# Woven state updates, a fourth expert buffer, and a new feature order in the expert weights

## The diff under test

- The state products of head h are done during the next projection, one part behind each of its tiles: four pairs of sequences behind tiles 0 to 3, the prompt state behind tile 4, the key rows of head h + 2 behind tile 5. They use the two banks of the head's numerator in place of the ring of three accumulation banks.
- A pair is sequences b and b + 4. The masked keys `wkm` hold both at once, and each product reads 32 partitions (sequence b from rows 0 to 31, b + 4 from rows 32 to 63) in place of 64.
- `cbuf` is stored and loaded in two halves with a semaphore each. The short convolution's first tap goes to ScalarE and all three taps are done tile by tile.
- `qk(h + 2)` comes before the head's sums and the next scores.
- The expert ring has four buffers. The fourth lies where `hT` and the projection ring were, so its first load waits for the last fill of the embedding product.
- w_down is laid out with rows 2p and 2p + 1 on partition p (one run of 8 KB), which were rows p and 128 + p (two runs of 4 KB). So the gate/up product takes every second feature as its moving columns.

```diff
-RING = 3
+RING = 4
+PAIR = (0, 2, 1, 3)
...
-        oT = at("oT", [P, KD, T], plan["cbuf"][0])
+        oT = at("oT", [P, KD, T], plan["qT"][0])
...
-        wkm = new("wkm", [NS, NB, DH])
+        wkm = new("wkm", [NS, 4, DH])
...
+        egu[3] = at("egu3", [P, 2, KD, FE], plan["hT"][0])
+        ed[3] = at("ed3", [P, 2, D], plan["egu3"][1])
...
-        b_gu = (bank[6], bank[7], bank[6])
+        b_gu = (bank[6], bank[7], bank[6], bank[7])
...
             def load_d(e, s, signal):
-                sp.dma_start(ed[s][:, :, :], row(w_d, e).rearrange("a (k p) c -> p (a k) c", p=P)).then_inc(signal, 16)
+                sp.dma_start(ed[s][:, :, :], row(w_d, e).rearrange("a (p k) c -> p (a k) c", p=P)).then_inc(signal, 16)
...
             for e in range(RING):
+                if e == RING - 1:
+                    sp.wait_ge(acc_full, index[("pp", KD - 1)] + 1)
                 load_gu(e, slot(e), gu_landed[slot(e)])
                 load_d(e, slot(e), d_landed[slot(e)])
...
-            def states(h):
-
-                pe.wait_ge(wk_ready, h + 1)
-                for b in range(NB):
-                    def mms(bk):
-                        for d in range(2):
-                            last = pe.matmul(bk[:, d * DH:(d + 1) * DH], wkm[:, b, d:DH:2], vn[0:NS, 2, h * DH:(h + 1) * DH], start=True, stop=True)
-                        return last
-                    fill(("C", h, b), mms)
+            def c_pair(h, i):
+
+                if i == 0:
+                    pe.wait_ge(wk_ready, h + 1)
+                    pe.wait_ge(hm_ready, h + 1)
+                else:
+                    pe.wait_ge(c_taken, NB * h + 2 * i)
+                b = PAIR[i]
+                for d in range(2):
+                    for r in range(2):
+                        q = slice(32 * r, 32 * r + 32)
+                        last = pe.matmul(b_num[r][:, d * DH:(d + 1) * DH], wkm[q, b, d:DH:2], vn[q, 2, h * DH:(h + 1) * DH], start=True, stop=True)
+                last.then_inc(c_full, 1)
...
             for h in range(H):
-                linear(MID[h][0], h_hi, h_lo, tiles=range(KD - 1))
+                linear(MID[h][0], h_hi, h_lo, tiles=range(KD - 1), after=state_part(h - 1))
                 pv(h)
                 linear(MID[h][0], h_hi, h_lo, tiles=(KD - 1,))
-                states(h)
+                if h + 2 < H:
+                    qk(h + 2)
                 head_sums(h)
                 if h + 1 < H:
                     scores(h + 1)
-                if h + 2 < H:
-                    qk(h + 2)
-            linear("o", h_hi, h_lo)
+            linear("o", h_hi, h_lo, after=state_part(H - 1))
...
                 for k in range(KD):
                     for j in range(2):
-                        last = pe.matmul(b_gu[s][j * CAP:(j + 1) * CAP, 0:FE], xb[:, s, k, :], egu[s][:, :, k, j * P:(j + 1) * P],
+                        last = pe.matmul(b_gu[s][j * CAP:(j + 1) * CAP, 0:FE], xb[:, s, k, :], egu[s][:, :, k, j:FE:2],
                                          start=(k == 0), stop=(k == KD - 1))
...
+            def first_tap(m):
+
+                act.wait_ge(cxe_ready, m + 1)
+                act.activation(uT[:, m, :], cxe[:, m, 0:UE - 2], ACT.Copy, scale=cols[:, m, R_SCW:R_SCW + 1]).then_inc(u_first, 1)
...
+            def new_states(h, m):
+
+                if h >= 0 and m < 4:
+                    dve.wait_ge(c_full, 4 * h + m + 1)
+                    for r in range(2):
+                        b = 4 * r + PAIR[m]
+                        c = cbuf[:, b, :, :].rearrange("p d e -> p (d e)")
+                        dve.scalar_tensor_tensor(c, c, wint[:, h % 2, b * TS + TS - 1:b * TS + TS], b_num[r][:, :], ALU.mult, ALU.add).then_inc(c_taken, 1)
```

More of the change, by code:

```diff
@@ L186, in hybrid_step @@
         ed = [None] * RING
-        for s in range(RING):
+        for s in range(RING - 1):
             egu[s] = new(f"egu{s}", [P, 2, KD, FE])
             ed[s] = new(f"ed{s}", [P, 2, D])
+        egu[3] = at("egu3", [P, 2, KD, FE], plan["hT"][0])
+        ed[3] = at("ed3", [P, 2, D], plan["egu3"][1])
+        assert plan["ed3"][1] <= plan["wring"][1]
         xs = new("xs", [P, KD, SLOTS])
@@ L192, in hybrid_step @@
         assert plan["ys"][1] - plan["ys"][0] >= 12288 + 4 * 3 * PAIRS
+        sq1 = at("sq1", [P, KD, T], plan["xq"][0])
         hn = at("hn", [P, 3, D], plan["ys"][0])
         hn_lo = at("hn_lo", [P, 3, D], plan["ys"][0], F32R)
[L196 to L205, removed]
+        ppr = at("ppr", [P, KD, T], plan["ed3"][1])
+        ios = at("ios", [P, PAIRS], plan["ppr"][1])
+        r1 = at("r1", [P, 3, 12], plan["ios"][1])
+        hn_hi = at("hn_hi", [P, 3, D], plan["w_hi"][1] - 4 * 3 * D, F32R)
+        assert plan["r1"][1] <= plan["hn_hi"][0]
+        wpp = at("wpp", [P, 2, D], plan["sq1"][1])
+        assert plan["wpp"][1] <= plan["xs"][1]
+        pgw = [at("pgw0", [P, KD, 512], plan["egu0"][0]), at("pgw1", [P, KD, 512], plan["egu1"][0])]
+        yn_hi = at("yn_hi", [P, ST, D], plan["egu2"][0], F32R)
+        sqm = at("sqm", [P, KD, T], plan["hn_hi"][0])
+        assert plan["yn_hi"][1] <= plan["xs"][0] and plan["sqm"][1] <= plan["w_hi"][1]
         yn_lo = at("yn_lo", [P, ST, D], plan["xs"][0], F32R)
@@ L271, in qk_fills, with kn_fills, section_with_states @@
         def qk_fills(h):
[L272 to L277, removed]
+            fills.extend([("qk", h, n) for n in range(4)])
+        def kn_fills(h):
+            fills.extend([("kn", h, n) for n in range(3)])
+        def section_with_states(name, by, h):
+            for m in range(KD):
+                section_one((name, m), by)
+                if h >= 0 and m == 4:
+                    section_one(("Cp", h), "act")
+                    section_one(("n", h), "dve")
+                if h >= 0 and m == 5 and h + 2 < H:
+                    kn_fills(h + 2)
         MID = [("sc", "act"), ("sx", "dve"), ("sb", "dve"), ("gb", "act")]
         qk_fills(0)
+        kn_fills(0)
         section("to", "act", 2)
         qk_fills(1)
+        kn_fills(1)
         for h in range(H):
-            section(*MID[h])
-            state_fills(h)
+            section_with_states(*MID[h], h - 1)
             if h + 2 < H:
                 qk_fills(h + 2)
-        section("o", "act")
+        section_with_states("o", "act", H - 1)
         section("tu", "act", 2)
@@ L394, in hybrid_step @@
         scores_full = sem("scores_full"); args_ready = sem("args_ready"); exps_ready = sem("exps_ready")
-        probs_ready = sem("probs_ready"); z_full = sem("z_full"); z_taken = sem("z_taken"); c_landed = sem("c_landed"); c_updated = sem("c_updated"); c_stored = sem("c_stored")
+        probs_ready = sem("probs_ready"); z_full = sem("z_full"); z_taken = sem("z_taken"); c_landed = sem("c_landed"); c_full = sem("c_full"); c_taken = sem("c_taken")
+        c_stored = [sem(f"c_stored{i}") for i in range(2)]; cxe_ready = sem("cxe_ready"); u_first = sem("u_first"); u_step = sem("u_step"); u_done = sem("u_done")
         pv_full = sem("pv_full"); hm_ready = sem("hm_ready"); hsq_ready = sem("hsq_ready")
@@ L492, in _ @@
             sp.wait_ge(tailn_stored, 32)
-            sp.wait_ge(c_stored, 16 * H)
+            for i in range(2):
+                sp.wait_ge(c_stored[i], 16 * H)
             sp.wait_ge(cp_stored, 16 * H)
@@ L503, in _ @@
             load_gu(RING, 0, gu_landed[0])
-            with sp.Fori(0, (E - FIRST) // RING) as i:
+            rounds = (E - RING - 1) // RING
+            with sp.Fori(0, rounds) as i:
                 for j in range(RING):
                     s = slot(j + 1)
[L507 to L513, removed]
+                    sp.wait_ge(gu_full, RING * i + (j + 2))
+                    load_gu(RING * i + (RING + j + 1), s, gu_landed[s])
+                    sp.wait_ge(y_full, RING * i + (j + 1))
+                    load_d(RING * i + (RING + j), slot(j), d_landed[slot(j)])
+            for e in range(RING * rounds + RING, E):
+                if e + 1 < E:
+                    sp.wait_ge(gu_full, e + 2 - RING)
+                    load_gu(e + 1, slot(e + 1), gu_landed[slot(e + 1)])
                 sp.wait_ge(y_full, e + 1 - RING)
@@ L682, in pv @@
                 moved(pe, ("v", 11))
-                pe.wait_ge(c_landed, 16 * (h + 1))
+                pe.wait_ge(c_landed, 32 * (h + 1))
+                if h:
+                    pe.wait_ge(c_taken, NB * h)
                 for r in range(2):
@@ L726, in states, with state_part, part @@
                 fill(("n", h), mms)
+            def state_part(h):
+                def part(m):
+                    if m < 4:
+                        c_pair(h, m)
+                    elif m == 4:
+                        prompt_state(h)
+                    elif m == 5 and h + 2 < H:
+                        kn_rows(h + 2)
+                return part if h >= 0 else None
             def head_sums(h):
@@ L734, in _ @@
             qk(0)
+            kn_rows(0)
             for j in range(2):
```

(115 more changed lines are left out.)

57 lines of the change are left out of this document (32 added, 25 removed).

## What the kernel has to compute

```python
h = rms_norm(x, g_mix)
xm, v, o_pre, i_pre, f_pre, s_b, s_c, s_x, gate_a, gate_b = split(h @ w_in)
q, k = headwise maps of silu(conv4(xm));  log_i, log_f from i_pre, f_pre
# per head, chunkwise:
num   = w_inter * (q @ c) + s @ v                  # out = num / max(|den|, exp(-m))
wk    = exp(lw - m_new) * k
c_new = decay * c + sum_s wk[s] (x) v[s]           # the matrix states
n_new = decay * n + sum_s wk[s]
u   = conv3(s_c * s_x);  y_b = (s_b * u) @ w_sout
y_a = (sigmoid(o_pre) * head_norm(hm)) @ w_a
x   = x + (sigmoid(gate_a) * y_a + sigmoid(gate_b) * y_b) @ w_o
# experts, top-2 of 32, each token weighted by combine[:, e]
for e in range(32):
    he  = silu(hf @ w_gate[e]) * (hf @ w_up[e])    # w_gate, w_up: 1024 x 256
    out = out + combine[:, e:e+1] * (he @ w_down[e])  # w_down: 256 x 1024
x = x + sigmoid(rms_norm(x, g_ple) @ w_ple_gate) * (p @ w_ple_proj)
```

## Where the time went without the edit

| what | value |
|---|---|
| time, median of 3 runs | 852.67 us (851.63 to 852.73) |
| the profiled execution: its own time, its span | 853.85 us, 851.8 us |
| TensorE matmul busy (share of the span) | 776.1 us (91%) |
| VectorE busy | 381.9 us (45%) |
| ScalarE busy | 275.8 us (32%) |
| GpSimd busy | 75.5 us (9%) |
| moved by DMA | 176.74 MB, mean 207 GB/s |
| chain that ended last: TensorE, DMA, VectorE | 67%, 16%, 9% |

### One profiled run, no edit

How to read it: one execution, slowest core, us unless ns; L and a number is a source line. 1 busy time by engine, 2 the same in 40 slices (tenths; PEclk the granted TensorE clock), 3 DMA queues, 4 the chain that set the end, 5 groups by cost and what they waited for, 6 DMA issues and landing times.

```text
span 851.8 us, 12509 instructions
## 1 busy us (share of the span) xinstructions
PE 776.1 (91%) x4888; PEld 603.4 (71%) x4888; DVE 381.9 (45%) x750; ACT 275.8 (32%) x513; POOL 75.5 (9%) x100
## 2 busy tenths in 40 slices
PE   6799999999999989999999978899988888887994
PEld 3789889798689788899999856755544444444872
DVE  3649423655394655594447457412111111113433
ACT  5444533132022132542434352322221112224332
POOL 3000040030020120100000151000000000000211
PEclk9999999999699999999999996999999999999997
DMA  9452425453443453445544157299999999997001
GB/s 282 138 149 75 124 58 146 160 175 105 155 148 100 161 192 105 163 152 150 149 148 148 50 200 294 99 362 416 417 417 418 418 418 416 417 418 294 1 0 62
DMA packets 76112, 176.74 MB, mean 207 GB/s; under 512 B 6227, under 2 KB 51635, under 8 KB 67876
## 3 DMA queue, kind: packets, MB, share of 16 engines
q1 hardware_dynamic: 70612, 155.99, 50.6%
q0 software_dynamic: 5456, 20.15, 6.6%
HBM read 165.15 MB, written 10.97 MB: 207 GB/s over the span
## 4 chain that ended last, share of the span: by engine, by line
PE 67%; DMA 16%; DVE 9%; ACT 4%; issue 1%; SPq 0%; POOL 0%; DVEq 0%; ACTq 0%
DMA egu<-in_w_up_dram 15%; PE bank L558 9%; PE bank L559 9%; PE bank L560 9%; PE bank L859 8%; PE bank L969 4%; PE bank L712 3%; PE bank L870 2%; ACT w_hi L1020 2%; DVE w_lo L1444 2%; PE bank L830 2%; PE bank L651 2%; PE bank L949 1%; PE bank L718 1%; PE bank L627 1%
## 5 line engine op out<-in xcount | busy, mean ns | idle before, releaser
L1444 DVE TENSOR_TENSOR w_lo<-wring,w_hi 128x1024 fp32r<-128x1024 f32 x84 | 102.6, 1225 | 134.6 <-ACT w_hi L1020 134.3
L558 PE MATMUL bank<-h_hi,w_hi 128*128 128x320 f32 x448 | 140.3, 313 | 10.9 <-DVE w_lo L1444 5.8
L1020 ACT ACTIVATE w_hi<-wring 128x1024 fp32r<-128x1024 f32 x84 | 88.5, 1057 | 171.3 <-PE bank L560 163.9
L859 PE MATMUL bank<-egu,xb 128*64 128x256 f32 x1024 | 119.3, 386 | 26.3 <-DMA egu<-in_w_up_dram 23.2
L559 PE MATMUL bank<-h_lo,w_hi 128*128 128x320 f32 x448 | 141.2, 315 | 0.0
L560 PE MATMUL bank<-h_hi,w_lo 128*128 128x320 f32 x448 | 139.7, 312 | 0.0
L859 PEld LDWEIGHTS bank<-egu,xb 128*64 128x64 f32 x1024 | 74.2, 138 | 62.2 <-issue 30.7
L558 PEld LDWEIGHTS bank<-h_hi,w_hi 128*128 128x128 f32 x448 | 86.3, 193 | 15.1 <-issue 7.4
L560 PEld LDWEIGHTS bank<-h_hi,w_lo 128*128 128x128 f32 x448 | 85.9, 192 | 0.0
L559 PEld LDWEIGHTS bank<-h_lo,w_hi 128*128 128x128 f32 x448 | 85.9, 192 | 0.1
L870 PE MATMUL bank<-ed,eh 128*64 128x512 f32 x256 | 62.0, 604 | 0.0
(11 more groups left out here) (393 smaller groups left out, 1261.1 us busy)
## 6 DMA issues: line engine op xcount, KB each, us to landing
wring<-in_w_in_dram SPq DMA_DIRECT2D x32, 1024.0 KB, 5.6
egu<-in_w_gate_dram SPq DMA_DIRECT2D x32, 1024.0 KB, 16.1
egu<-in_w_up_dram SPq DMA_DIRECT2D x32, 1024.0 KB, 18.2
ed<-in_w_down_dram SPq DMA_DIRECT2D x32, 1024.0 KB, 18.7
cbuf<-in_state_mlstm_C_dram POOLq DMA_DIRECT2D x4, 2048.0 KB, 8.3
out_dram<-cbuf POOLq DMA_DIRECT2D x4, 2048.0 KB, 8.5
wring<-in_w_sout_dram SPq DMA_DIRECT2D x4, 1024.0 KB, 5.2
wring<-in_w_a_dram SPq DMA_DIRECT2D x4, 1024.0 KB, 5.2
```

The source lines that it names most:

```text
L558: pe.matmul(bk[:, 0:T], w[:, k, 0, :], hi[:, k, 0:T], start=(k == 0), stop=False)
L859: last = pe.matmul(b_gu[s][j * CAP:(j + 1) * CAP, 0:FE], xb[:, s, k, :], egu[s][:, :, k, j * P:(j + 1) * P], start=(k == 0), stop=(k == KD ...
L1020: last = act.activation(hi[:, :, c, :], w[:, :, c * P:c * P + P], ACT.Copy)
L1444: last = dve.tensor_tensor(lo[:, :, a], w[:, :, a], hi[:, :, c, :].bitcast(F32), ALU.subtract)
```

## Expected

The prediction took TensorE to bound the mixer and the weight stream the expert stage. Its terms, 15 + 4 + 4 + 7.5 + 1 = 31.5 us off, gave 821 us, range 808 to 839.

## Timing with the edit

Faster: a run takes 2.5% less time than it did.

The kernel takes 831.06 us (median of 4 runs, 830.73 to 832.05) against 852.7 us, a ratio of 0.9747 with a 95% interval of 0.973 to 0.9764: 21.6 us faster. The forecast was 31.5 us off, 821 us, with 808 to 839 as its range.

What follows compares the result with a forecast made beforehand.

Steps and rivals of the forecast that it cites:

- The narrow products: Mixer: state products, 35.0 us on TensorE, run as two side-by-side 32-row tiles at little more than half cost; 15 us off.
- The clock: Mixer: half clock at 215 to 225 us, behind a gap, costs about 6 us and may recur elsewhere; 4 us counted.
- The idle time: Mixer: weaving state products between projection tiles should remove the idle time around them; 4 us off.
- The fourth buffer: Expert stage: 3.15 MB loaded into the stream's nearly empty stretch from 530 us; all 7.5 us off.
- w_down in longer runs: Expert stage: longer runs might lift the weight stream's rate slightly; 1 us off.
- The strided moving columns: Expert gate/up products: stepping over every second feature should cost nothing; TensorE's 25 us of slack would hide a little.
- The rival, half rate and 900 us: Gate/up: strided operand reads at half rate, 119.3 us doubles, TensorE overruns the stream; about 900 us, slower given 0.06.

## Review

### Why the prediction was right in its direction and too large by ten microseconds

The time fell by 21.6 us (852.7 to 831.06), and the main cause is two separate gains that add up: 12.3 us in the mixer and the routing behind it, where the state products became pairs of 32-row matmuls woven between projection tiles, and 9.9 us in the expert stage, mostly by the fourth buffer, without which the kernel took 838.03 us. The forecast was 31.5 us, with 23 in the mixer and 8.5 in the experts.

- **The narrow products: 15 us forecast, 11.7 measured at full clock.** Before, the products took 35.0 us and after 18.3, a fall of 16.7. The trace of before head by head shows that not all of this is narrowness. TensorE's products of head 2, then of head 1:

```profile
L712 PE MATMUL bank<-vn,wkm 64*128 64x256 f32 x32 | 7.5, 383 | 1.0 <-DVE s L1622 1.0
...
L712 PE MATMUL bank<-vn,wkm 64*128 64x256 f32 x32 | 12.6, 576 | 1.0 <-DVE cxe L1617 1.0
```

  Heads 0, 2 and 3 took 7.5 us each and head 1, most of it at half clock, 12.6. At full clock the wide products cost 30.0 us, and so the pairs save 11.7. The forecast took its share of the whole 35.0 and then counted the clock once more as a term of its own: the 5.1 us of head 1 stood in both.
- **The clock: 4 us forecast, 7 measured.** The half-clock stretch behind 213 us is gone: 5.1 us in the products of head 1 and 1.9 in the prompt state's products behind them (9.5 us before, 7.6 after). The price named in the forecast for that stretch, about 6 us, was nearly right; the term kept only 4. With the weave and wide products they ran at full clock too, in the one trace of that kernel (32.0 us, 390 ns a record), so the weave is the likely reason; that it keeps the clock up in every run isn't shown, since the other runs of that kernel had a lower mean clock (0.974 to 0.981 against 0.984).
- **The idle time: 4 us less forecast, 3.9 us more measured.** This is the step that failed. TensorE was idle for 9.4 us between 100 and 499 us before, and for 13.4 us between 100 and 487 us after. The stretch before and its longest wait, then the stretch after and its waits:

```profile
100.00:499.00 399.00, 389.56 (x2389) 346.08 (x2389) 216.20 (x336) 130.05 (x191) 43.64 (x41) 0.97 0.43 134
PE bank L558 <- DVE w_lo L1444: 5.8, 3, 3.1
...
100.00:487.00 387.00, 373.65 (x2391) 328.24 (x2390) 200.63 (x329) 133.94 (x199) 43.28 (x48) 1.00 0.44 138
PE bank L774 <- ACT hsq L1203: 6.7, 4, 2.1
PE bank L680 <- DVE cxe L1703: 1.9, 1, 1.9
PE bank L680 <- DVE s L1711: 1.6, 1, 1.6
PE bank L579 <- DVE w_lo L1520: 1.0, 1, 1.0
PE bank L672 <- DVE cxe L1703: 0.8, 1, 0.8
```

  The old idle time did go: the waits in front of the state products (2.7 us) are gone, and those for the split weights fell from 5.8 to 1.0 us. But 11.0 us of new waits came. The block that was taken apart had a use that no row of waits showed: while TensorE worked through it, VectorE formed the head's outputs and ScalarE squared them. With the block gone, TensorE comes to the head's sums of squares 6.7 us too early in four places, between one head and the next. Another 4.3 us it waits before the products for the next keys and queries, until VectorE has emptied the accumulation banks. Putting sums and scores behind one more tile cut the wait for the squares to 2.1 us and let the expert stage begin 4.1 us earlier in its trace; the times, 0.973 and 0.9747 of the kernel before, can't be told apart.
- The three measured terms come to 14.8 us and the mixer's gain is 12.3. Part of the rest is the clock again. Behind the last and longest wait for the squares (2.15 us) the sums of head 3 ran for the most part at half clock, 2.45 us where those of head 1 took 1.34:

```profile
218.99 1.34 PE L774 MATMUL bank<-hsq,ones 128*128 128x320 f32 x4 [1.61 <-ACT hsq L1203]
...
324.23 2.45 PE L774 MATMUL bank<-hsq,ones 128*128 128x320 f32 x4 [2.15 <-ACT hsq L1203]
```

  That is 1.1 us, and the three groups of projection products took 422.0 us where they took 421.2. What is left isn't assigned.
- **The fourth buffer: 7.5 us forecast, 7.0 to 7.3 measured.** The stream moves 3.15 MB in the time in which it had waited, and it still sets the end: TensorE runs without a wait for weights from 580 to 660 us and then waits 0.9 us an expert until the last one. That the empty stretch at the start of the stream could be filled, at nearly the full worth of one expert's load, was read rightly.
- **w_down in longer runs: 1 us forecast, more measured, its size open.** The stream went from 418 to 422 GB/s, and back to 418 with the old layout. With the old layout the kernel took 835.71 us, about 5 us more, but in its trace the expert stage was only 0.7 us longer, and 2.4 of the 3.5 us more in the span lie in the output part, at clocks of 0.84 and 0.92. With the new layout and three buffers the expert stage was 3.5 us shorter than before, 2.2 of them behind the fifth expert's load; the 88 MB that are left there take 2.0 us less at 422 GB/s than at 418. So the sign is shown and the size is open. The Trainium skill, DMA: Bandwidth & Descriptors, section Specifications, puts the smallest transfer for line rate at 512 B. Runs of 4 and 8 KB are both above it, and 418 against 422 GB/s here says that a 1% difference remains.
- **The strided moving columns: no cost forecast, 3.7 us measured in TensorE's busy time, none seen in the kernel's time.** The median matmul record went from 379 to 388 ns and the group from 119.3 to 123.0 us; back on adjacent columns it took 117.6 us, and the kernel was still slower. TensorE had room for it, since it still waits 9.9 us for w_up, but less room than before: in 580 to 730 us it is busy 141.9 of 150. The rival, half rate and 900 us, was ruled out by this.

**Neither half of the mixer's change pays alone.** With the weave kept and the products wide again, the kernel took 848.05 us, and its trace issued the first expert load at 502.5 us, where it was 499.6 before: the weave by itself gave the mixer nothing. With the narrow products in one block over two banks, the kernel took 856.7 us and issued that load at 513.5 us: narrow products so placed cost the mixer 13.9 us. (Before, the block had a ring of three banks; narrow products over more banks than two weren't tried.) Together the two halves bring it to 487.7. The smaller parts of the change (the state buffer in two halves, a tap of the short convolution on ScalarE) were in both of these kernels, so they didn't give the mixer's gain by themselves either; their share in it isn't shown. The wide block had a balance: VectorE's update of a sequence takes 0.75 us and its product 0.94 (7.5 us for eight), so VectorE kept up, just. A pair of narrow products takes 1.14 us for two sequences and VectorE 1.4, and VectorE comes to it only when its other work is done, so in a block TensorE waits (24.8 us) and its clock falls (29.2 us of products in place of 18.3). VectorE's update in the kernel before, then in the narrow block:

```profile
216.16 0.75 DVE L1594 SCALAR_TENSOR_TENSOR cbuf<-cbuf,wint,bank 128x512 f32<-128x512 f32 x1 [0.85 <-PE bank L712]
...
222.62 1.40 DVE L1678 SCALAR_TENSOR_TENSOR cbuf<-cbuf,wint,bank 128x512 f32<-128x512 f32 x2
```

Spread between tiles, VectorE has the whole next tile to catch up, and the narrow products wait for nothing (0.0 us). The Trainium skill, TensorEngine Tiling (Array Packing), section PSUM Bottleneck, says that tiling speeds up TensorE but not the emptying of PSUM, which may then become the limit; the trace of the narrow block agrees, with 21.6 us of waits for VectorE's reads of the two banks.

### What to carry to other kernels

- Before adding a clock term to a saving, split the group's busy time by occurrence: one slow copy among four turns a mean into a sum that already holds the clock.
- A block of work that is moved away was also hiding something. List what the other engines did while it ran, and give each of those chains a new cover, or the gain comes back as idle time.
- When TensorE's part of a producer and consumer pair gets faster, compare its new time with the consumer's before deciding where to put it: faster products only pay where the reader has other time to catch up.

### What the runs showed of the hardware

- Two float32 matmuls over 32 rows each, in different row groups and banks, run side by side: a group of four (8 records) took 1.14 us, where four over 64 rows took 2.00 us in the same place. The Trainium skill, TensorEngine Tiling (Array Packing), section Key Properties, says that tiles load weights and multiply independently; the trace agrees in kind, with a factor of 1.75, where 2 would mean that neither costs the other anything.
- A float32 moving operand that steps over every second element took 388 ns for 256 columns (median of 1024 records) against 379 for adjacent ones, 2.4% more, and 379 again when the columns were adjacent again.
- TensorE's clock fell to half in the wide block of head 1, behind a gap of 1.01 us, in a stretch in which TensorE was busy 14.0 of 15 us; it didn't fall in the same products of head 2, behind a gap of about the same length (1.0 us). In the narrow block of head 1 it was 0.77 from 220 to 225 us, with TensorE busy 1.46 of 5 us and a gap of 3.54 us, and 0.50 in the ten microseconds after. In the changed kernel it stayed at 1.00 behind a wait of 1.61 us at 219 us, and was 0.73 from 325 to 330 us, behind one of 2.15. What decides it isn't settled by these runs.
